# Output projection and final norm in token groups of 304 and 240 instead of 272 and 272

**Profile.** The page is one execution under the profiler, slowest core; times in us unless marked ns, Lnnn a source line. Parts: engine busy times, 40 slices in busy tenths (PEclk is TensorE's granted clock), DMA queues, the critical chain, the costliest instruction groups (busy, mean ns, idle before and its releaser), DMA issues.

```text
span 587.8 us, 10924 instructions
## 1 busy us (share of the span) xinstructions
PE 540.6 (92%) x4076; PEld 492.3 (84%) x4076; DVE 420.0 (71%) x833; ACT 306.5 (52%) x736; POOL 302.6 (51%) x281
## 2 busy tenths in 40 slices
PE   0999999999899999989999999899999999899992
PEld 0899999999857889988999999687778777679992
DVE  4889998999997967897657113856875866883044
ACT  6766265395467974655326325355446354537220
POOL 4778768898998960773737841101201301426034
PEclk9999999999999999999999999999999999999997
DMA  7323223213304320340133322020030031121003
GB/s 256 117 83 110 67 85 97 84 44 109 91 2 120 107 93 1 106 141 22 42 103 98 116 77 73 9 85 19 2 93 19 2 109 38 54 55 55 1 30 123
DMA packets 31397, 43.17 MB, mean 73 GB/s; under 512 B 5840, under 2 KB 21744, under 8 KB 31344
## 3 DMA queue, kind: packets, MB, share of 16 engines
q1 hardware_dynamic: 31344, 42.47, 24.3%
HBM read 37.25 MB, written 3.10 MB: 69 GB/s over the span
## 4 chain that ended last, share of the span: by engine, by line
PE 55%; DVE 23%; POOL 8%; issue 6%; ACT 5%; DMA 2%; POOLq 0%; DVEq 0%; ACTq 0%; SPq 0%
PE ps L477 14%; PE ps L479 13%; PE ps L478 13%; DVE ps L1062 8%; POOL part L1420 4%; PE ps L1806 3%; PE ps L1847 3%; PE ps L1827 2%; POOL rtop_lo L468 2%; ACT probs L900 2%; DVE probs L1314 1%; POOL rlow_lo L468 1%; DVE rowmax L1287 1%; DVE ps L989 1%; PE ps L1779 1%
## 5 line engine op out<-in xcount | busy, mean ns | idle before, releaser
L468 POOL TENSOR_TENSOR rlow_lo<-stage,rlow_hi 128x384 fp32r<-128x384 f32 (+2 forms) x88 | 97.7, 1127 | 193.6 <-ACT rlow_hi L462 193.6
L477 PE MATMUL ps<-act_hi,rlow_hi 128*128 128x272 f32 (+1 forms) x368 | 109.5, 298 | 8.5 <-POOL rlow_lo L468 4.4
L1062 DVE SCALAR_TENSOR_TENSOR ps<-v,vecs,ps 128x574 f32<-128x574 f32 x158 | 115.5, 814 | 0.0
L477 PE MATMUL ps<-act_hi,rtop_hi 128*128 128x272 f32 x376 | 109.7, 292 | 3.1 <-DVE v L1033 1.7
L479 PE MATMUL ps<-act_hi,rtop_lo 128*128 128x272 f32 x376 | 108.8, 289 | 0.0
L478 PE MATMUL ps<-act_lo,rtop_hi 128*128 128x272 f32 x376 | 108.2, 288 | 0.0
L479 PE MATMUL ps<-act_hi,rlow_lo 128*128 128x272 f32 (+1 forms) x368 | 107.0, 291 | 0.0
L478 PE MATMUL ps<-act_lo,rlow_hi 128*128 128x272 f32 (+1 forms) x368 | 106.8, 290 | 0.0
L477 PEld LDWEIGHTS ps<-act_hi,rlow_hi 128*128 128x128 f32 (+1 forms) x368 | 69.4, 189 | 11.2 <-POOL rlow_lo L468 5.2
L477 PEld LDWEIGHTS ps<-act_hi,rtop_hi 128*128 128x128 f32 x376 | 70.8, 188 | 4.1 <-POOL rtop_lo L468 2.0
L468 POOL TENSOR_TENSOR rtop_lo<-stage,rtop_hi 128x384 fp32r<-128x384 f32 (+1 forms) x55 | 62.5, 1161 | 22.4 <-ACT rtop_hi L462 22.4
(11 more groups left out here) (209 smaller groups left out, 1238.5 us busy)
## 6 DMA issues: line engine op xcount, KB each, us to landing
stage<-w_in SPq DMA_DIRECT2D x64, 192.0 KB, 2.5
stage<-w_bi SPq DMA_DIRECT2D x24, 256.0 KB, 2.8
stage<-w_ao SPq DMA_DIRECT2D x16, 256.0 KB, 2.9
stage<-w_bo SPq DMA_DIRECT2D x16, 256.0 KB, 2.7
stage<-w_qb SPq DMA_DIRECT2D x16, 192.0 KB, 2.6
xT<-x_t SPq DMA_DIRECT2D x4, 544.0 KB, 5.6
y_out<-xT SPq DMA_DIRECT2D x16, 136.0 KB, 1.8
stage<-w_kb SPq DMA_DIRECT2D x8, 256.0 KB, 2.6
```

The costliest lines, as they stand in the source:

```text
L468: nc.gpsimd.tensor_tensor(l, stage[:, u % STAGES, 0:unit_cols(u)], h.bitcast(F32), ALU.subtract).then_inc(lo_done, 1)
L477: nc.tensor.matmul(out, wh, xh, start=start, stop=False)
L1062: ins = nc.vector.scalar_tensor_tensor(out=dst, in0=src, scalar=tap, in1=dst, op0=ALU.mult, op1=ALU.add)
```

**Timings so far.**

- median of 3 runs: 589.88 us (589.6 to 591.36)
- profiled execution: time / span: 589.5 us / 587.8 us
- TensorE busy over the span: 540.6 us (92%)
- 527.4 to 564.0 us (projection up to the end of task 12): DVE busy 7.87, ACT 17.15, POOL 10.14 us
- 564.0 to 576.6 us (tasks 13 to 15): TensorE busy 12.19 of 12.60 us
- 576.6 to 587.8 us (norm of half 1, stores): TensorE busy 0.72, DVE 6.25, POOL 4.54 of 11.20 us
- GpSimd's idle time before its work on half 1: 5.49 us, ended by the reciprocal

**Computes.**

```python
def mla_mixer(u, pos, c, kr, k_pos, blocked, w_b_in, g_q_a, w_q_b, w_kv_b, w_b_out):
    ...
    o = o.reshape(B, T, N_HEADS * V_HEAD)
    return (o * jax.nn.silu(z)) @ w_b_out

def trunk(...):
    for layer in range(DEPTH):
        u = rmsnorm(h, g_pre[layer])
        ...
        h = h + rmsnorm(out, g_post[layer])
    return h, jnp.stack(new_conv, axis=0), c_new, kr_new
```

**Patch.** The output projection, its norm, the residual addition and the store work on tokens 0 to 303 and 304 to 543 in place of 0 to 271 and 272 to 543. All stages ahead of it (the attention's projections too) keep their halves of 272. The buffer of squares becomes one flat tile in which each group has its own stride. Counts and order of the instructions stay.

```diff
+FINAL_TOKENS = ((0, 304), (304, T))
...
-        right, (fsq,) = region("right", ("fsq", [P, NB, 6, HB], F32))
+        right, (fsq,) = region("right", ("fsq", [P, 6 * T], F32))
...
+        def fblk(b):
+            return slice(*FINAL_TOKENS[b])
+        def flen(b):
+            return FINAL_TOKENS[b][1] - FINAL_TOKENS[b][0]
+        def fsquares(b, i, n=1):
+            first = 6 * FINAL_TOKENS[b][0] + flen(b) * i
+            got = fsq[:, first:first + n * flen(b)]
+            return got if n == 1 else got.rearrange("p (i t) -> p i t", i=n)
...
-                sp.dma_start(y_out[:, m, blk(b)], xT[:, m, blk(b)]).then_inc(outs_done, 16)
+                sp.dma_start(y_out[:, m, fblk(b)], xT[:, m, fblk(b)]).then_inc(outs_done, 16)
...
-                    nc.scalar.activation(o_hi[:, k, blk(0)], zs[:, k, blk(0)], ACT.Copy).then_inc(oe_hi, 1)
+                    nc.scalar.activation(o_hi[:, k, fblk(0)], zs[:, k, fblk(0)], ACT.Copy).then_inc(oe_hi, 1)
...
-                nc.scalar.activation(fsq[:, b, m if m < 6 else m - 4, :], ps[:, f_bank(n), 0:HB], ACT.Square).then_inc(fsq_done, 1)
+                nc.scalar.activation(fsquares(b, m if m < 6 else m - 4), ps[:, f_bank(n), 0:flen(b)], ACT.Square).then_inc(fsq_done, 1)
...
-                    rstd = rstd_b[:, blk(b)]
+                    rstd = rstd_b[:, fblk(b)]
...
-                    nc.gpsimd.tensor_tensor(zs[:, m, blk(b)], zs[:, m, blk(b)], rstd_b[:, blk(b)],
+                    nc.gpsimd.tensor_tensor(zs[:, m, fblk(b)], zs[:, m, fblk(b)], rstd_b[:, fblk(b)],
...
-                    last = mm3(ps[:, f_bank(n), 0:HB], cols(slot(U_BO + 8 * (m // 4) + k), P * (m % 4)), o_hi[:, k, blk(b)],
-                               o_lo[:, k, blk(b)], k == 0, k == KD - 1)
+                    last = mm3(ps[:, f_bank(n), 0:flen(b)], cols(slot(U_BO + 8 * (m // 4) + k), P * (m % 4)), o_hi[:, k, fblk(b)],
+                               o_lo[:, k, fblk(b)], k == 0, k == KD - 1)
...
-                    ins = nc.tensor.matmul(ps[:, 5, 0:HB], ones[:], fsq[:, 1, i, :], start=i == 0, stop=last)
+                    ins = nc.tensor.matmul(ps[:, 5, 0:flen(1)], ones[:], fsquares(1, i), start=i == 0, stop=last)
```

More of the change, by code:

```diff
@@ L579, in sqrt_of @@
             def sqrt_of(n, b=None):
-                s = slice(0, T) if b is None else blk(b)
+                s = slice(0, T) if b is None else blk(b) if n < N_F else fblk(b)
                 act.wait_ge(var_done, n + 1)
@@ L929, in oo_split @@
                 b, k = O_LATE[n]
-                nc.scalar.activation(o_hi[:, k, blk(b)], zs[:, k, blk(b)], ACT.Copy).then_inc(oo_hi, 1)
+                nc.scalar.activation(o_hi[:, k, fblk(b)], zs[:, k, fblk(b)], ACT.Copy).then_inc(oo_hi, 1)
             def evac_f(n):
@@ L936, in evac_f @@
                     act.wait_ge(fsum_done, 1 + b)
-                nc.scalar.activation(fsq[:, b, m if m < 6 else m - 4, :], ps[:, f_bank(n), 0:HB], ACT.Square).then_inc(fsq_done, 1)
+                nc.scalar.activation(fsquares(b, m if m < 6 else m - 4), ps[:, f_bank(n), 0:flen(b)], ACT.Square).then_inc(fsq_done, 1)
                 if n < F_EVACS:
-                    nc.scalar.activation(zs[:, m, blk(b)], ps[:, f_bank(n), 0:HB], ACT.Copy,
+                    nc.scalar.activation(zs[:, m, fblk(b)], ps[:, f_bank(n), 0:flen(b)], ACT.Copy,
                                          scale=vecs[:, V_POST1 + m:V_POST1 + m + 1]).then_inc(f_evac, 1)
@@ L1350, in _ @@
                 dve.wait_ge(oo_hi, n + 1)
-                nc.vector.tensor_tensor(o_lo[:, k, blk(b)], zs[:, k, blk(b)], o_hi[:, k, blk(b)].bitcast(F32),
+                nc.vector.tensor_tensor(o_lo[:, k, fblk(b)], zs[:, k, fblk(b)], o_hi[:, k, fblk(b)].bitcast(F32),
                                         ALU.subtract).then_inc(oo_lo, 1)
             for b, more, count in ((0, 2, 4), (1, 2, 8), (0, 4, 10), (0, 2, 12)):
-                fold(fsq[:, b, 0:2, :], fsq[:, b, more:more + 2, :], fsq_done, count, fsum_done, {10: 1, 12: 3}.get(count, 0))
+                fold(fsquares(b, 0, 2), fsquares(b, more, 2), fsq_done, count, fsum_done, {10: 1, 12: 3}.get(count, 0))
             for b in range(NB):
                 dve.wait_ge(fstat_done, b + 1)
-                variance(N_F + b, ps[:, 4 + b, 0:HB], D, b)
+                variance(N_F + b, ps[:, 4 + b, 0:flen(b)], D, b)
                 inverse(N_F + b, rstd_b, b)
@@ L1367, in scale @@
                     m = tiles[i]
-                    rstd = rstd_b[:, blk(b)]
+                    rstd = rstd_b[:, fblk(b)]
                     if b and m >= 4:
                         dve.wait_ge(fsq_done, 2 * KD)
-                        out = ps[:, m - 4, 0:HB]
+                        out = ps[:, m - 4, 0:flen(b)]
                         return out, link(nc.vector.scalar_tensor_tensor(
@@ L1374, in scale @@
                             op0=ALU.mult, op1=ALU.mult))
-                    out = ps[:, 6 + i % 2, 0:HB]
+                    out = ps[:, 6 + i % 2, 0:flen(b)]
                     if i >= 2 and not b:
                         dve.wait_ge(y_done, i - 1)
-                    return out, link(nc.vector.tensor_tensor(out, zs[:, m, blk(b)], rstd, ALU.mult))
+                    return out, link(nc.vector.tensor_tensor(out, zs[:, m, fblk(b)], rstd, ALU.mult))
                 following = scale(0)
@@ L1385, in _ @@
                     dve.wait_ge(dve_self, at)
-                    nc.vector.tensor_tensor(xT[:, m, blk(b)], part_of, xT[:, m, blk(b)], ALU.add).then_inc(y_done, 1)
+                    nc.vector.tensor_tensor(xT[:, m, fblk(b)], part_of, xT[:, m, fblk(b)], ALU.add).then_inc(y_done, 1)
         @block.gpsimd
@@ L1541, in _ @@
                 for k in O_EARLY_AT.get({U_BO + 4: 30, U_BO + 5: 31}.get(u), ()):
-                    rest(zs[:, k, blk(0)], o_hi[:, k, blk(0)], o_lo[:, k, blk(0)], k + 1, oe_lo, oe_hi)
+                    rest(zs[:, k, fblk(0)], o_hi[:, k, fblk(0)], o_lo[:, k, fblk(0)], k + 1, oe_lo, oe_hi)
                 lo(pool, u)
@@ L1556, in _ @@
                         pool.wait_ge(pool_self, base + i)
-                        nc.gpsimd.tensor_tensor(xT[:, before, blk(b)], xT[:, before, blk(b)], zs[:, before, blk(b)],
+                        nc.gpsimd.tensor_tensor(xT[:, before, fblk(b)], xT[:, before, fblk(b)], zs[:, before, fblk(b)],
                                                 ALU.add).then_inc(y_done_pool, 1)
                 pool.wait_ge(pool_self, base + len(tiles))
-                nc.gpsimd.tensor_tensor(xT[:, tiles[-1], blk(b)], xT[:, tiles[-1], blk(b)], zs[:, tiles[-1], blk(b)],
+                nc.gpsimd.tensor_tensor(xT[:, tiles[-1], fblk(b)], xT[:, tiles[-1], fblk(b)], zs[:, tiles[-1], fblk(b)],
                                         ALU.add).then_inc(y_done_pool, 1)
@@ L1899, in fstat0 @@
                 for i in range(2):
-                    last = nc.tensor.matmul(ps[:, 4, 0:HB], ones[:], fsq[:, 0, i, :], start=i == 0, stop=i == 1)
+                    last = nc.tensor.matmul(ps[:, 4, 0:flen(0)], ones[:], fsquares(0, i), start=i == 0, stop=i == 1)
                 last.then_inc(fstat_done, 1)
```

**Forecast.** TensorE was taken to bound the kernel from 527.4 to 564 us, with half 1's chain behind it. Matmuls -0.2 us and the tail's terms summed to about -1.2 us: 588.7 us, range 587.0 to 590.5.

**Outcome.** New time over old: 0.9947, so faster.

The changed kernel takes 587.52 us (median of 4 runs, 587.34 to 587.79) against 590.62 us of the kernel before on the same chip: a ratio of 0.9947, 95% interval 0.9923 to 0.9971. Timed again (6 runs, beside 25 of the kernel before), it takes 587.58 us against 589.73 us: 0.9958, 0.9945 to 0.9970. The two medians of before differ because its executions lie in two groups, 17 of the 25 at 589.4 to 590.1 us with a mean granted clock of 0.992 to 0.994 and 8 at 591.2 to 591.9 us with 0.985 to 0.988; the second pair is the better size of the gain, 2.15 us, since its median lies in the lower group.

A forecast was written before the change was run, and what follows sets the result against it.

The forecast's parts named there:

- Rate of the products: One-pass matmuls: starts go by columns, about 0.45 ns each, so an estimated 0.140 us at 304 columns and 0.110 us at 240.
- Products in sum: Matmuls behind the attention: 168 x 32 columns more, 192 x 32 fewer, -0.35 us; counted as -0.2 us with the attention.
- The norm of the last group: Half 1's chain at the end: reciprocal on at most -0.2 us, GpSimd -0.5 us, square, variance, root and sums -0.2 us.
- the store's -0.1 us: Half 1's store at the end of the kernel: claimed to get some 0.1 us shorter.
- Room of the first group's norm: Half 0's norm gets longer but has room, as GpSimd sits idle for 5.5 us before half 1 comes.
- The way to slower: Half 1's 240-column matmuls fall to the two-pass rate, 0.41 us each: 54 us more, 644 us; chance about one in seven.
- the 24 longer products: 24 of half 0's 192 matmuls run inside the attention, get longer there and may take back all of the -0.35 us.

**Why the prediction was right in its columns and missed half of the gain.**

Measured, the change is worth 2.15 us (ratio 0.9958, 0.9945 to 0.9970; 0.9947 in the first timing). The forecast was 588.7 us, 1.2 us under the kernel before, with 587.0 to 590.5 us as the range; it gave the same time a chance of 0.61 and a faster one 0.22, and did not say from which difference on a time counts as faster. The time, 587.5 us, lies in the range; the gain of 0.4% is small, but clear of the spread of the runs.

The main cause has two halves of the same size. Half is what was forecast: the columns. With only the early split (of the attention's output into high and low parts, during the attention) widened to 304 tokens, and all products and the norm left at 272, the kernel took 588.66 us, and the full change 587.58 us, so the columns bring 1.08 us. The other half was not forecast: that widened split alone brought 1.07 us (588.66 against 589.73 us), because a short VectorE instruction in the attention no longer meets a GpSimd instruction and takes 0.21 us in place of 1.30 us. So the columns alone, sized rightly, come to 588.65 us, next to the forecast; that the whole change still lies in the range is owed to the width of the range, not to the reasoning.

- Rate of the products. The forecast read 0.45 ns a column from starts at 400 and 256 columns and estimated 0.140 us at 304 and 0.110 us at 240. The trace after has 0.14 and 0.11 us. Right.
- Products in sum. It counted -0.35 us behind the attention, up to all of it taken back within, and -0.2 us in all. Measured: -0.43 us behind the attention and +0.14 us in the stretch with the longer early products, so -0.29 us. Right.
- The norm of the last group. It counted -0.2 us for the reciprocal, -0.5 us for GpSimd, -0.2 us for square, sums, variance and root. Measured: 1.86 to 1.67 us, 4.54 to 4.10 us, 2.15 to 2.01 us from the last square to the reciprocal, and -0.80 us for the whole stretch. With the groups exchanged (240 first, 304 last) the same stretch is 9.40 us in place of 8.63 us, and that kernel is 1.04 us slower than before. Right. Of the store's -0.1 us nothing was seen (+0.08 us).
- Room of the first group's norm. It said that GpSimd's idle time takes up the longer first group. GpSimd's idle time ahead of the last group fell from 5.49 to 3.14 us, and what ended it was still the reciprocal, so nothing was delayed. Right.
- The way to slower. A fall of the 240-column products to the rate of the plain float32 ones, 644 us, did not come: they take 0.11 us each, in line with their columns. The rate was priced from a row with 0.46 us for 272 columns and called two-pass; that row holds two instructions, and 0.46 us is nearly four times the 0.125 us of a one-pass product.
- The step that missed half of the gain: of the attention the forecast said only that the 24 longer products may take back 0.35 us. It put the longer early split on ScalarE and GpSimd at nothing, without a reason. The split itself is off the chain, but the GpSimd instruction behind the split, a weight remainder of 1.27 us, collided before with a VectorE instruction of 2 elements that is on the chain: both began at 509.38 us and ended together, 1.30 us where the usual is 0.17 us. With the split's extra columns the remainder starts 0.15 us behind the instruction, VectorE goes first, and the instruction takes 0.21 us. The clue stood in the chain of the kernel before, at 509.38 us; the forecast's account began at 527.4 us.

That the order of the two decides is shown in both directions: with the columns of the changed kernel, but the remainder put 0.3 us sooner in front of the instruction, it takes 1.02 us and the kernel 588.43 us, 0.85 us more. By the Trainium skill, "SBUF — State Buffer", section "Who interferes with whom", VectorE in its two-port mode (which a `tensor_scalar`, as this instruction is, can enter) and GpSimd contend for a shared pair of ports, and whoever issues first has it for the whole instruction. The traces agree in the order: started with the GpSimd instruction or behind it, it takes 1.02 to 1.30 us, ahead of it 0.21 us. That the port pair is the cause is that page's statement; the runs here show the waiting and its order, not the ports.

**What to carry to other kernels.**

When work is split in groups one behind another, the last group sets the tail: here 32 of 272 columns moved from the last group to the first brought about 1.1 us for no cost, as long as the first group's norm fits in the idle time ahead of the last one. Before costing a change, look on the chain for short instructions that take many times their median and end together with one of another engine: they may be collisions, which a run that changes only the order of the two can show, and here a shift of 0.15 us between the two starts gave 1.07 us. Such a gain is fragile: it hangs on the order of two starts. An order that the program enforces would be safer; no run here tries one.

**What the runs showed of the hardware.**

A wait of this kind is written into the waiting instruction's duration, not into an idle time. The row-maximum scaling has a median of 170 ns in 36 instructions and a maximum of 1297 ns. Other instances, of the same length in all kernels here, end within 0.03 us of a GpSimd instruction too; from the timeline of the kernel before, 370.36 + 1.27 = 371.63 us against 370.38 + 1.27 = 371.65 us, and 422.17 against 422.19 us:

```profile
370.36 1.27 POOL L468 TENSOR_TENSOR rlow_lo<-stage,rlow_hi 128x512 fp32r<-128x512 f32 x1 [4.11 <-ACT rlow_hi L462]
370.38 1.27 DVE L1291 TENSOR_SCALAR negmax<-rowmax 128x2 f32<-128x2 f32 x1
...
419.64 2.53 POOL L468 TENSOR_TENSOR rlow_lo<-stage,rlow_hi 128x512 fp32r<-128x512 f32 x2 [3.49 <-ACT rlow_hi L462]
...
421.06 1.13 DVE L1291 TENSOR_SCALAR negmax<-rowmax 128x2 f32<-128x2 f32 x1
```

The change also made one such wait longer: the next row-maximum instruction behind the one at 509.38 us takes 0.34 us in the kernel before (at 514.31 us) and 0.47 us in the changed one (at 513.63 us), and ends in both within 0.04 us of GpSimd's split, which is the longer one in the changed kernel; it is not on the chain of either. VectorE's copies out of PSUM keep their time beside GpSimd: the one at 510.11 us in the changed kernel takes 0.68 us within the remainder, as the one at 510.79 us in the kernel before takes behind it.

In the traced execution of the kernel with 240 tokens first, which took 592.65 us against a median of 590.77 us, TensorE's clock fell behind the collision: the windows 513 to 515 and 515 to 517 us have a granted clock of 0.53 and 0.61 (column behind POOL), close to the lower level of 1.2 GHz. There 16 products of values took 1.89 us and the 8 transposes behind them 1.91 us, against 1.09 us for each in the kernel before, whose clock stayed at 1.00. TensorE had waited 0.53 and 0.86 us just before. But in the trace of the kernel before it waited 0.67 and 0.86 us at the same place without a fall, so that the collision's wait brings the fall is not shown.

```profile
511.00:513.00 2.00, 0.91 (x2) 0.30 (x2) 1.24 (x4) 1.98 (x6) 0.00 (x0) 1.00 0.49 124
513.00:515.00 2.00, 1.99 (x17) 1.67 (x18) 1.76 (x6) 1.21 (x4) 1.68 (x3) 0.53 0.02 7
515.00:517.00 2.00, 2.00 (x16) 1.56 (x16) 0.45 (x2) 1.08 (x4) 1.01 (x1) 0.61 0.01 1
```

The one-pass float32r products keep their rate a column below 256 columns: their starts lie 0.11 us apart at 240, in line with 0.12 at 256, 0.14 at 304 and 0.18 at 400.
